# A hybrid decoder step on one core: a fourth mixed chunk in a raw weight slot, a later split of the value weights, and a causal mask added by VectorE

**Trace summary.** The page is one execution under the profiler, slowest core; times in us unless marked ns, Lnnn a source line. Parts: engine busy times, 40 slices in busy tenths (PEclk is TensorE's granted clock), DMA queues, the critical chain, the costliest instruction groups (busy, mean ns, idle before and its releaser), DMA issues.

```text
span 2453.3 us, 39409 instructions
## 1 busy us (share of the span) xinstructions
PE 2388.7 (97%) x16242; PEld 2303.0 (94%) x16242; DVE 1251.9 (51%) x1732; ACT 724.7 (30%) x1414; POOL 830.2 (34%) x554
## 2 busy tenths in 40 slices
PE   8999989999999999999999999899999999999998
PEld 7988879999999999999998888798999999999998
DVE  7766665563343343443475666546544333433445
ACT  5244442532121111212333444425221221212122
POOL 2177745322222222212233667631321222222221
PEclk9999999999999999999999999999999999999999
DMA  4365553211111111111223656430111111111112
GB/s 161 100 198 178 186 192 112 70 52 52 43 43 51 43 51 43 34 51 51 68 74 122 190 163 204 169 114 27 61 35 51 51 51 43 46 48 43 51 43 73
DMA packets 78059, 210.86 MB, mean 86 GB/s; under 512 B 8236, under 2 KB 29508, under 8 KB 77682
## 3 DMA queue, kind: packets, MB, share of 16 engines
q1 hardware_dynamic: 58000, 141.03, 17.8%
q0 software_dynamic: 18496, 67.58, 8.3%
q10 hardware_dynamic: 1458, 0.78, 0.1%
HBM read 181.35 MB, written 20.01 MB: 82 GB/s over the span
## 4 chain that ended last, share of the span: by engine, by line
PE 77%; DVE 7%; POOL 7%; issue 5%; ACT 2%; DMA 1%; ACTq 0%; SPq 0%; POOLq 0%; DVEq 0%
PE bank L995 37%; PE bank L1021 18%; PE bank L576 6%; PE bank L624 5%; POOL arena L1452 3%; PE bank L1071 2%; POOL arena L1444 2%; POOL w_lo L1406 1%; PE bank L711 1%; PE bank L767 1%; DVE act_lo L2128 1%; PE bank L790 1%; DVE parts_b L2340 1%; PE bank L686 1%; DVE arena L2138 1%
## 5 line engine op out<-in xcount | busy, mean ns | idle before, releaser
L1535 POOL TENSOR_TENSOR w_lo<-w_raw,w_hi 128x1024 fp32r<-128x1024 f32 x120 | 311.4, 2602 | 1039.3 <-ACT w_hi L1927 1039.3
L995 PE MATMUL bank<-act_hi,w_hi 128*128 128x344 f32 x1968 | 418.7, 321 | 1.6 <-POOL w_lo L1535 1.6
L995 PE MATMUL bank<-act_hi,w_lo 128*128 128x344 f32 x1968 | 417.5, 320 | 0.0
L995 PE MATMUL bank<-act_lo,w_hi 128*128 128x344 f32 x1968 | 415.5, 319 | 0.0
L1927 ACT ACTIVATE w_hi<-w_raw 128x1024 fp32r<-128x1024 f32 x126 | 131.4, 1060 | 853.5 <-PE bank L995 616.9
L995 PEld LDWEIGHTS bank<-act_hi,w_hi 128*128 128x128 f32 x1968 | 331.1, 188 | 3.0 <-POOL w_lo L1535 2.2
L995 PEld LDWEIGHTS bank<-act_hi,w_lo 128*128 128x128 f32 x1968 | 333.0, 189 | 0.0
L995 PEld LDWEIGHTS bank<-act_lo,w_hi 128*128 128x128 f32 x1968 | 327.9, 188 | 0.0
L2561 DVE TENSOR_TENSOR resid<-bank,resid 128x1032 f32<-128x1032 f32 x160 | 197.1, 1232 | 200.8 <-PE bank L1021 200.8
L1406 POOL TENSOR_TENSOR w_lo<-w_raw,w_hi 128x1024 fp32r<-128x1024 f32 (+1 forms) x62 | 150.0, 2420 | 200.7 <-ACT w_hi L1582 171.3
L576 PE MATMUL bank<-act_hi,w_hi 128*128 128x344 f32 x640 | 213.3, 333 | 1.9 <-ACT arena L1641 1.8
(11 more groups left out here) (281 smaller groups left out, 4542.8 us busy)
## 6 DMA issues: line engine op xcount, KB each, us to landing
w_raw<-in_w_up SPq DMA_DIRECT2D x88, 512.0 KB, 3.5
w_raw<-in_w_down SPq DMA_DIRECT2D x44, 512.0 KB, 3.5
w_raw<-in_w_in SPq DMA_DIRECT2D x32, 512.0 KB, 4.4
out<-arena SPq DMA_DIRECT2D x22, 512.0 KB, 3.6
arena<-arena SPq DMA_DIRECT2D x64, 129.0 KB, 2.4
w_raw<-in_w_out SPq DMA_DIRECT2D x16, 448.0 KB, 4.1
mix_spill<-arena SPq DMA_DIRECT2D x12, 516.0 KB, 3.5
arena<-in_x_prompt SPq DMA_DIRECT2D x8, 512.0 KB, 10.2
```

The source lines that it names most:

```text
L995: ins = pe.matmul(grp(u[0])[:, t, :], w_of(w, l, n, k), x[:, k, cols(t)], start=(k == 0 and n_ == 0), stop=(k == KC - 1 and n_ == 2))
L1535: pool.tensor_tensor(w_lo[:, slot, :], w_raw[:, r % SLOTS, 0:1024], w_hi[:, slot, :].bitcast(F32), ALU.subtract).then_inc(w_lo_done, 1)
```

**Starting point.**

| what | value |
|---|---|
| time, median of 3 (lowest to highest) | 2449.57 us (2448.94 to 2451.72) |
| profiled execution, its own time | 2455.09 us |
| its span | 2453.3 us |
| TensorE matmul busy | 2388.7 us (97%) |
| VectorE busy | 1251.9 us (51%) |
| GpSimd busy | 830.2 us (34%) |
| ScalarE busy | 724.7 us (30%) |
| chain that ended last: PE, DVE, POOL | 77%, 7%, 7% |

**Reference program.**

```python
def diff_core(q, k, v, q_pos, k_pos, lam):
    s = jnp.einsum('bqhcd,bkhcd->bhcqk', q, k).astype(F32) * (HEAD_DIM ** -0.5)
    mask = k_pos[None, :] <= q_pos[:, None]
    s = jnp.where(mask, s, -jnp.inf)
    p = jax.nn.softmax(s, axis=-1)
    a = p[:, :, 0] - lam * p[:, :, 1]
    return jnp.einsum('bhqk,bkhe->bqhe', a.astype(v.dtype), v)

def layer(x, pos, prev_pool, prev_conv, attend, lam_init, p):
    h = rms_norm(x, p['norm1_g'])
    proj = h @ p['w_in']                     # columns: pool(512) | q(512) | k(512) | v(512)
    ...
    o = attend(q, k, v, lam)                 # 4 heads, two score maps each; samples read the paged cache
    attn_y = (rms_norm(o, p['subln_g']) * (1.0 - lam_init)).reshape(B, T, ATTN_W)
    x = x + jnp.concatenate([pool_y, attn_y.astype(pool_y.dtype)], axis=-1) @ p['w_out']
    f, new_conv = conv_ffn(rms_norm(x, p['norm2_g']), ...)
    return x + f, k, v, new_pool, new_conv
```

**Modification.** It has three parts. First, the mask: the two mask matmuls of each score block go, and VectorE adds the mask to the diagonal tile of each map in PSUM before it takes the minima. Second, the mixed chunks: four instead of three go through raw weight slots, chunk 5's separate buffer goes, and the order of splitting, of use in the first output projection and of loads is changed to match. Third, orders on GpSimd and VectorE: the split of the value weights moves from step 1 to step 3, behind the first value gathers; one key sum moves from step 2 to step 3; and at step 5 the sample weights are made ahead of the block's combination.

```diff
--- before.py
+++ after.py
@@ -66,7 +66,7 @@
 U_LAYER = U_FFN + 3 * FC
 
 
-CHUNKS, RAW_CHUNKS, CHUNK_AT = 6, 3, 18
+CHUNKS, RAW_CHUNKS, CHUNK_AT = 6, 4, 18
 R_LAYER = U_LAYER + RAW_CHUNKS
 
 ORDER = [7, 0, 6, 1, 5, 2, 4, 3]
@@ -74,10 +74,10 @@
 FILL = [30, 36, 24, 34, 22, 32, 18, 20]
 FILL_OUT = [27, 60, 63, 74, 66, 74, 66, 54]
 FILL_TAIL = 20
-CHUNK_ORDER = (0, 1, 2, 3, 4, 6, 5)
-FIRST_OUT = [(0, 0), (0, 1), (0, 2), (1, 0), (1, 1), (1, 2), (0, 3), (0, 4), (1, 3), (0, 5), (0, 6), (1, 4), (1, 5),
+CHUNK_ORDER = (0, 1, 2, 3, 4, 5, 6)
+FIRST_OUT = [(0, 0), (0, 1), (0, 2), (0, 3), (0, 4), (1, 0), (1, 1), (1, 2), (1, 3), (0, 5), (1, 4), (1, 5), (0, 6),
              (1, 6)]
-KEYS_IN = [(0, 1), (2, 3), (4, 5), (6, 7), (), (), (), ()]
+KEYS_IN = [(0, 1), (2, 3), (4,), (5, 6, 7), (), (), (), ()]
 AHEAD = [4, 0, 0, 0, 0, 0, 6, 0]
 LATE = (1, 2, 3, 4)
 SLICE, SLICE_OUT = 3 * KC, 3 * (KC - 1)
@@ -194,7 +194,7 @@
         CON_AT = SBUF_AT[0]
         con = sb("con", [P, CON_W])
         par = sb("par", [P, DEPTH, P])
-        mask = sb("mask", [P, 2, P], BF16)
+        mask = sb("mask", [P, P], BF16)
         stat = sb("stat", [P, 2, 8])
         small = sb("small", [P, 48])
         nrs = sb("nrs", [P, QT_N + 1])
@@ -302,6 +302,7 @@
         d_done, y_sent, roped, qk_done = (sem("pool_d_done"), sem("y_done"), sem("roped"), sem("self_scores"))
         q_spilled, q_spread = sem("q_spilled"), sem("q_spread")
         k_mul, k_red = sem("k_multiplied"), sem("k_reduced")
+        masked = sem("masked")
         att_bias, exp1_done, eps_done, att_sq, att_rms = (sem("att_bias"), sem("exp1_done"), sem("att_eps"),
                                                           sem("att_squares"), sem("att_rms"))
         mix_hi_done, rms_sum = sem("mix_hi_done"), sem("rms_sum")
@@ -451,7 +452,7 @@
         def chunk_buf(l, c):
             if c < RAW_CHUNKS:
                 return w_raw[:, raw_chunk(l, c) % SLOTS, :]
-            return (rot, k_buf[0], v_T, q_buf[0])[c - RAW_CHUNKS]
+            return (rot, k_buf[0], q_buf[0])[c - RAW_CHUNKS]
 
         def slot_of(l, n):
             return (l * U_LAYER + n) % SLOTS
@@ -687,9 +688,7 @@
                                   start=True, stop=True)
                 last = [bank[:, b + i // 4, (i % 4) * P:(i % 4 + 1) * P] for b, _ in halves]
                 for c, (b, rows) in enumerate(halves):
-                    pe.matmul(last[c], q[rows, i * P:(i + 1) * P], k[rows, i * P:(i + 1) * P], start=True, stop=False)
-                for c, (b, rows) in enumerate(halves):
-                    pe.matmul(last[c], mask[:, 0, :], mask[:, 1, :], start=False, stop=True
+                    pe.matmul(last[c], q[rows, i * P:(i + 1) * P], k[rows, i * P:(i + 1) * P], start=True, stop=True
                               ).then_inc(bank_full[b], 1)
 
             def turn_p(it, s, r):
@@ -1182,12 +1181,9 @@
                 else:
                     if c == RAW_CHUNKS:
                         sp.wait_ge(roped, 2 * it + 2)
-                    elif c == RAW_CHUNKS + 1:
+                    else:
                         full(sp, ("s", it - 1, QT_N - 1, 1))
                         freed(sp, ("kt", it - 1, 1))
-                    else:
-                        full(sp, ("vt", it, 1))
-                        full(sp, ("vs", it))
                     sp.dma_start(chunk_buf(l, c), spill[c]).then_inc(chunk_in[c - RAW_CHUNKS], 16)
 
             def rotate(it, n):
@@ -1336,15 +1332,15 @@
                     load_k(h + 3)
                     store_k(it + 1)
                     if h == N_HEADS - 2:
+                        load_chunk(l, 4)
+                        load_chunk(l, 5)
+                        load_q(h + 3)
                         load_chunk(l, 3)
-                        load_chunk(l, 4)
-                        load_q(h + 3)
                     spread_q(it + 1)
                     if h < N_HEADS - 2:
                         load_q(h + 3)
                     store_small_k(it + 1)
                 store_v(it + 1)
-                load_chunk(l, 5)
                 for m in range(2, KC):
                     load_out(l, m)
                 load_last(l)
@@ -1488,8 +1484,6 @@
                                 split_lo(l, U_V(h + 1))
                             load(it, 4)
                             load(it, 5)
-                            if not final:
-                                split_lo(l, U_V(h + 1))
                         if s == 2:
                             load(it, 6)
                             load(it, 7)
@@ -1499,6 +1493,8 @@
                             k_product(it, 7)
                             load(it, 8)
                             load(it, 9)
+                            if not final:
+                                split_lo(l, U_V(h + 1))
                         if s == 4:
                             load(it, 10)
                             load(it, 11)
@@ -1842,6 +1838,8 @@
                         if h == N_HEADS - 2 and s == 7:
                             chunk_high(l, 0)
                             chunk_high(l, 1)
+                        if final and s == 0:
+                            chunk_high(l, 5)
                         take_p(it, s, 0)
                         if s == 7 and not final:
                             take_small_q(it + 1)
@@ -1853,8 +1851,6 @@
                             for n in slices_in(s, FILL, SLICE, 0):
                                 if h < N_HEADS - 2 or n < 7:
                                     (take_k, take_q, take_v)[n // NT](it + 1, n % NT)
-                        if final and s == 0:
-                            chunk_high(l, 3)
                         late = not final and s in LATE
                         if s >= 1:
                             if not late:
@@ -1863,15 +1859,12 @@
                             take_out(it - 1, QT_N - 1)
                         if h == N_HEADS - 2 and s == 7:
                             take_v(it + 1, NT - 2)
-                        if final and s == 0:
-                            chunk_high(l, 4)
                         if s == 0:
                             take_small_v(it)
                             if h:
                                 take_out(it - 1, QT_N)
                             if final:
                                 chunk_high(l, 6)
-                                chunk_high(l, 5)
                             split_hi(l, U_V(h + 1))
                         if s == 5:
                             if not final:
@@ -1891,7 +1884,9 @@
                                 if h < N_HEADS - 2 or n < 7:
                                     (take_k, take_q, take_v)[n // NT](it + 1, n % NT)
                             if h == N_HEADS - 2 and s == 7:
+                                chunk_high(l, 3)
                                 take_v(it + 1, NT - 1)
+                                chunk_high(l, 4)
                             if late:
                                 take_out(it, s - 1)
                             if s in (3, 6):
@@ -2050,8 +2045,7 @@
 
 
             dve.wait_ge(table_in, 16)
-            step(dve.tensor_copy(mask[:, 0, :], ident))
-            step(dve.tensor_copy(mask[:, 1, :], c_("causal")))
+            step(dve.tensor_copy(mask[:, :], c_("causal")))
             step(dve.memset(nrs[:, :], 1.0))
             dve.wait_ge(params_in, 16)
             for l in range(DEPTH):
@@ -2290,6 +2284,11 @@
                 width = (ORDER[s] + 1) * P
                 for c in range(2):
                     b = full(dve, ("s", it, s, c))
+                    last = flat(b)[:, width - P:width]
+                    dve.tensor_tensor(last, last, mask[:, :], ALU.add).then_inc(masked, 1)
+                for c in range(2):
+                    dve.wait_ge(masked, (it * QT_N + s) * 2 + c + 1)
+                    b = USE["s", it, s, c][0]
                     dve.tensor_reduce(stat[:, s % 2, c:c + 1], flat(b)[:, 0:width], AX_X, ALU.min
                                       ).then_inc(att_bias, 1)
 
@@ -2436,12 +2435,12 @@
                         ahead, behind = s == QT_N - 1 and not final, s == 1 and not final
                         if ahead:
                             normalise(it, s - 1)
+                        if follows:
+                            maxima(*after)
                         if h == N_HEADS - 2 and s == 7:
                             chunk_low(l, 0)
-                        if follows:
-                            maxima(*after)
                         if final and s == 0:
-                            chunk_low(l, 2)
+                            chunk_low(l, 4)
                         if s == 5:
                             soft_sums(it)
                         if s >= 1:
@@ -2459,10 +2458,15 @@
                             add_out(l, 0)
                             add_out(l, 1)
                         if follows:
+                            if s == 5 and not final:
+                                soft_weights(it)
```

(7 more changed lines are left out.)

**Effect.** Run time went up by 1.5%.

The kernel became slower: 2488.01 us against 2450.64 us for the kernel before on the same chip, a ratio of 1.0153 with a 95% interval of 1.0138 to 1.0168, some 37 us. The span of the profiled execution is 2486.4 us (it was 2453.3 us), TensorE's busy time 2389.2 us (2388.7 us), and the mean granted clock 0.985 (0.994). TensorE's busy time is almost the same, although 128 mask matmuls are gone; it waits more, and does more of its work at the lower clock.

A forecast was written before the change was run, and what follows sets the result against it. TensorE was taken to set the pace in both layers' attention, running dry in a few places repeated in every head. From 2449.6 us, -7.7 - 5 - 5 - 2 + 6 = -13.7 us gave 2436 us, range 2425 to 2449 us.

The forecast's parts named there:

- earlier value gathers may give 2 us: TensorE's wait for the sample values, 8.4 us, put down to ScalarE but perhaps pages too: 2 us back.
- The two waits that should shrink: Key transposes waiting 6.4 us for sample weights, first output projection 7.7 us for low halves: 5 us back from each.
- The mask term: Score blocks: dropped mask matmuls save TensorE 7.7 us; VectorE's additions, 33 us in all, mostly hide and cost 6 us.
- The way to the other side that was named: Short slack before combinations: 22 us of additions show, chunk and sample waits stay, 2459 us; slower had chance 0.10.

**Why the prediction was wrong.**

The forecast was 2436 us, within 2425 to 2449 us, and the kernel took 2488 us.

**The step that failed** is "earlier value gathers may give 2 us", the only place that the later split of the value weights had in the sum. It looked at what the move gives GpSimd and put what waits for the split at nothing. The split frees the raw slot of the next value-weight load; that load stands in SyncE's queue ahead of the transfers that rotate the next head's keys; VectorE needs the rotated keys at step 4; and TensorE's matmul for the sample sums needs a bank that a normalisation behind that on VectorE frees. With the split at step 3 the transfers of the second head were issued at 239.65 us in place of 217.94 us, and TensorE stood still for 41.1 us in six places. **This is the main cause of the slowdown, and it is shown:** the late split alone, in the kernel before, added 48.6 us; putting it back in the changed kernel brought 2488.0 us to 2445.6 us; and issuing the rotation ahead of the load, with the split still late, brought it to 2435.6 us and the wait to 2.6 us.

The Trainium skill, "DMA: Bandwidth & Descriptors", section "Anatomy of one DMA — SWDGE (gpsimd) path", says that DMA engines do not wait on semaphores: any wait happens on the issuing sequencer, before dispatch. That section is on DMAs issued by GpSimd; here SyncE issues them, and the trace agrees: the key rotation went out 0.5 us behind the load (239.14 and 239.65 us), and 15 us ahead of it (216.57 and 231.18 us) where the two were exchanged.

**The wait was not the whole price.** After one stall of 6.9 us the granted clock was 0.50 for the next 6 us of work, which cost about 3 us more; after another it was under 4 us of work. Over the whole span TensorE lost an estimated 23 us to the lower clock after the change and 12 us before it (busy time in stages of 1 us, times what the granted clock lacked). With this the account roughly closes: all listed waits of TensorE grew by 88.1 - 56.4 = 31.7 us, the clock took 11 us, the mask matmuls gave back 7.7 us, 35 us together, and the spans of the two profiled executions differ by 33.1 us.

**The two waits that should shrink did.** 5 us each were expected back from making the sample weights earlier and from splitting two chunks earlier. Both waits, 6.4 and 7.7 us, vanished, others grew, and this part of the change alone, with one moved key sum, was 10.6 us faster. The sum of the two terms was right, partly by luck: the vanished waits are 14.1 us, the wait of the sample values shrank by 3.5 us as well, and other waits grew by some 7 us (additions to the output and sample minima).

**The mask term was mis-sized.** It stood at -7.7 us for TensorE and +6 us for VectorE, -1.7 us together; the mask alone cost 10.6 us. The saving of TensorE was there (0.15 us in the block that was read), and an addition took 293 ns where 260 ns were estimated. What was wrong is where they were expected to show. The forecast looked at the wait of the scores for a combination, 1.2 us in all, and took the rest as hidden; with the mask moved alone that wait did not grow, but the waits for projection banks (1.8 to 6.1 us) and for chunk halves (7.7 to 10.0 us) did. That they stand behind the additions in VectorE's and ScalarE's orders is an argument, not shown apart. The wait for the sample minima grew too (2.5 to 6.1 us), but as much in kernels without the additions. In the two profiled executions the listed waits grew by 10.0 us and the spans differ by 2.5 us; how the rest of the 10.6 us between the medians splits was not resolved. Beside the other parts, with the split early, the additions cost 6 to 9 us (2445.6 us with them, 2439.4 us without, on two chips).

**The way to the other side that was named** (short slack before every combination, so that 22 us of the additions show, 2459 us) was not what happened: the loss of the change came from elsewhere, and the waits before combinations did not grow. Its price for the mask, 22 - 7.7 = 14.3 us, was nearer to the 10.6 us that the mask alone cost than the forecast's -1.7 us, but for another reason than it gave.

**The 2 us for earlier gathers were meant for a wait that they did not shorten.** The wait of the sample values stayed at 8.4 us with the late split alone, and fell to 4.9 us in the run with the chunks and orders changed but the split early; which of these moves did it was not tried. Where the rotation goes first, so that the late split holds no queue, it was still some 8 us faster than the early one (2435.6 against 2443.6 us, on two chips, size uncertain), part of it by a clock that no longer fell at step 4.

**What to carry to other kernels.**

An instruction that frees a buffer has a second reader, the queue that issues the load into it, and everything behind that load in the same queue. Before it is moved later, follow its semaphore to the issuing queue and list what stands behind the load there; here two exchanged lines in that queue were worth 52 us. And slack read from one wait holds for that wait alone: work added to an engine can show at other things on it that somebody needs.

**What the runs showed of the hardware.**

The rotated keys, 129 KB a transfer, take 2.4 us to land by the median over the kernel, but 8.1 us where they were issued right behind a load of 512 KB and beside gathers, with the DMA engines at a share of 0.95 to 1.07 of their time for 6 us of that. Which of the two slowed them was not tried apart.

The granted clock showed two levels around a stall: 1.00 before TensorE stopped, 0.50 (1.2 of 2.4 GHz) in the later part of the stall and for the first work after it, then 1.00 again. The Trainium skill, "TensorE: Matmul & The Clock Gate", Part 1, also gives two levels, half and full rate, and the trace agrees. A stall is therefore worth reading together with the clock of the stretch behind it, where an estimated 11 us of the price stood here, beside 41.1 us of waiting.
